# Expert tokens gathered in transposed form, and weights loaded into five once-used places

## What was changed

The gather writes the tokens already transposed: a 128-column piece of `xn_moe` is stationary and the one-hot matrix (96 or 64 columns) is moving, and VectorE copies the result with one or two copies in place of 8 or 12 transposes. The PSUM banks are shared out anew. The once-used places become five: the areas of the two gain rows and of `y_main` and `y_sum` are filled with the loads 19 and 20 first. The final gain is loaded later, during expert 6.

```diff
-            gain_moe = sb(s, "gain_moe", [P, D], F32)
-            gain_out = sb(s, "gain_out", [P, D], F32)
-            y_main = sb(s, "y_main", [SLOT_TOKENS, D], F32)
-            y_sum = sb(s, "y_sum", [SLOT_TOKENS, D], F32)
+            gains = sb(s, "gains", [P, 2 * D], F32)
+            y_area = sb(s, "y_area", [P, 2 * D], F32)
...
-        ONCE = 3
+        ONCE = 5
...
-        LIGHT_GATE, LIGHT_UP = 5, 4
+        LIGHT_GATE, LIGHT_UP = 6, 7
...
-        TOKEN_BANKS = (6, 7)
...
+        def token_banks(e):
+            return (4, 5) if light(e - 1) else (6, 7)
+        def token_width(e):
+            return LIGHT_TOKENS if light(e) else SLOT_TOKENS
...
-                return (raw_more[:, 2], raw_more[:, 1], xn_out.rearrange("p t d -> p (t d)"))[n - RING]
+                return (raw_more[:, 2], raw_more[:, 1], xn_out.rearrange("p t d -> p (t d)"), gains[:],
+                        y_area[:])[n - RING]
...
-        MAIN_BANKS = [6, 7, 2, 3, 0, 1]
+        MAIN_BANKS = [4, 5, 2, 3, 0, 1]
...
+                    elif n in (RING + 3, RING + 4):
+                        sp.wait_ge(gained, TAIL_GAINED - 1)
...
-            pool.dma_start(gain_out[:], norm_final.partition_broadcast(P)).then_inc(moe_in, 16)
...
+                    if e == E - 2:
+                        pool.wait_ge(freed, p * ALL_LEFT + gone(*LOADS[RING + 3]))
+                        pool.sem_inc(pool_link, 1)
+                        pool.dma_start(gain_out, norm_final.partition_broadcast(P)).then_inc(moe_in, 16)
...
-            def token_rows(p, e):
-
+            def gather_tokens(p, e):
+
+                width = token_width(e)
+                each = KT if light(e) else 4
                 pe.wait_ge(onehot_ready, p * ONE_HOTS + 2 * (e + 1))
                 if e == 1:
                     pe.wait_ge(xn_ready, TT + LRU_NORMED + 3)
-                if packed(e):
-                    outs = [(QUARTERS[2 * h + b], TOKEN_BANKS[0], b, h) for h in range(2) for b in range(LIGHT_BLOCKS)]
-                    rounds = [outs]
-                else:
-                    rounds = [[(QUARTERS[b], TOKEN_BANKS[h], b, h) for b in range(LIGHT_BLOCKS if light(e) else BLOCKS)]
-                              for h in range(2)]
-                for outs in rounds:
+                if light(e - 1) and not light(e - 2):
+                    pe.wait_ge(main_ready, p * MAIN_DONE + 6 * normals_before[e - 1])
+                for a in range(KT):
+                    cols = slice(a % each * width, (a % each + 1) * width)
                     for t in range(TT):
-                        for rows_q, bank, b, h in outs:
-                            mm = tile(rows_q, bank, slice(0, BANK), onehot[:, t, QUARTERS[b]],
-                                      xn_moe[:, t, h * BANK:(h + 1) * BANK], start=t == 0, stop=t == TT - 1)
+                        mm = pe.matmul(psum[:, token_banks(e)[a // each], cols], xn_moe[:, t, a * P:(a + 1) * P],
+                                       onehot[:, t, 0:width], start=t == 0 and a % each == 0, stop=t == TT - 1,
+                                       skip_group_check=True)
                 mm.then_inc(tokens_ps, 1)
...
-            def transpose_tokens_of(p, e):
-
-                to_xg = gathered[e % 2]
+            def copy_tokens_of(p, e):
+
+                width = token_width(e)
+                each = KT if light(e) else 4
                 dve.wait_ge(tokens_ps, p * (E - 1) + e)
...
-                for to in range(4):
-                    for b in range(LIGHT_BLOCKS if light(e) else BLOCKS):
-                        ins = dve.transpose(to_xg[QUARTERS[to], :, QUARTERS[b]], rows_of[QUARTERS[b], :, QUARTERS[to]])
+                for h in range(KT // each):
+                    ins = dve.tensor_copy(gathered[e % 2][:, each * h:each * (h + 1), 0:width],
+                                          psum[:, token_banks(e)[h], 0:each * width].rearrange("p (a b) -> p a b", b=width))
                 return ins
```

More of the change, by code:

```diff
@@ L158, in trunk @@
             xg_odd = sb(s, "xg_odd", [P, KT, SLOT_TOKENS], F32)
+        gain_moe, gain_out = gains[:, 0:D], gains[:, D:2 * D]
+        y_main, y_sum = y_area[0:SLOT_TOKENS, 0:D], y_area[0:SLOT_TOKENS, D:2 * D]
         NO_ROW = E * SLOT_TOKENS
@@ L347, in trunk @@
         assert len(RING_PLACES) == RING
-        ONCE = 3
+        ONCE = 5
         m_landed = [sem(f"m_landed{n}") if part else landed[s] for n, (s, part) in enumerate(RING_PLACES)]
-        m_landed += w_in_then_once[0:ONCE]
+        m_landed += w_in_then_once + [sem("y_area_landed")]
         freed = sem("freed")
@@ L542, in flushed_before @@
             return sum(light(k) and not light(k - 1) for k in range(1, e))
-        TOKEN_BANKS = (6, 7)
-        def packed(e):
-            return light(e) and light(e - 1)
+        def token_banks(e):
+            return (4, 5) if light(e - 1) else (6, 7)
+        def token_width(e):
+            return LIGHT_TOKENS if light(e) else SLOT_TOKENS
         def light_bank(e):
@@ L688, in trunk @@
         ONCE_GONE = max(gone(*LOADS[i]) for i in (RING, RING + 1))
+        GAINS_IN = 32
         FLUSHES = flushed_before(E)
@@ L709, in before_ring @@
             if n >= RING:
-                return 1
+                return 1 if n < RING + len(w_in_then_once) else 0
             s, part = RING_PLACES[n]
@@ L799, in pass_loads @@
                             sp.wait_ge(added, p * 8)
+                        elif n == RING + 3:
+                            sp.wait_ge(moe_in, p * 16 + GAINS_IN)
+                        elif n == RING + 4:
+                            sp.wait_ge(y_stored, p * STORED + ROWS_CLEARED)
                         elif over > ALL_LEFT:
@@ L936, in _ @@
             pool.dma_start(wr[:], moe_w_router[0].rearrange("(k p) e -> p k e", p=P)).then_inc(moe_in, 16)
-            pool.dma_start(gain_moe[:], norm_ffn[1].partition_broadcast(P)).then_inc(moe_in, 16)
-            pool.dma_start(gain_out[:], norm_final.partition_broadcast(P)).then_inc(moe_in, 16)
+            pool.dma_start(gain_moe, norm_ffn[1].partition_broadcast(P)).then_inc(moe_in, 16)
             pool.memset(ones[:], 1.0).then_inc(const, 1)
@@ L990, in _ @@
                     if not light(e):
-                        pool.dma_start(y_rows[row:row + SLOT_TOKENS, :], y_sum[:]).then_inc(y_stored, 16)
+                        pool.dma_start(y_rows[row:row + SLOT_TOKENS, :], y_sum).then_inc(y_stored, 16)
                     else:
@@ L2086, in normal_expert @@
                         if (m, w) == (3, 0):
-                            token_rows(p, e + 1)
+                            gather_tokens(p, e + 1)
                         if w == 0:
@@ L2778, in _ @@
             residual(0)
-            dve.wait_ge(moe_in, 48)
+            dve.wait_ge(moe_in, GAINS_IN)
             dve.tensor_tensor(wr_gain[:], wr[:], par[:, MOE_GAIN:MOE_GAIN + KT].unsqueeze(2).broadcast_to([P, KT, E]),
@@ L2785, in _ @@
             dve.wait_ge(rstd_ready, MOE_ROOTS + 1)
-            dve.scalar_tensor_tensor(out=xn_moe[:, 0], in0=res[:, 0], scalar=rstd[:, 0:1], in1=gain_moe[:],
+            dve.scalar_tensor_tensor(out=xn_moe[:, 0], in0=res[:, 0], scalar=rstd[:, 0:1], in1=gain_moe,
                                      op0=ALU.mult, op1=ALU.mult).then_inc(xn_ready, 1)
@@ L2997, in next_tokens @@
             def next_tokens(p, e):
-                transpose_tokens_of(p, e + 1).then_inc(xg_v, 1)
+                copy_tokens_of(p, e + 1).then_inc(xg_v, 1)
             def normal_expert(p, e):
@@ L3077, in _ @@
                 dve.wait_ge(added, p * 8 + 12)
+                dve.wait_ge(moe_in, p * 16 + (GAINS_IN + 16))
             dve.wait_ge(squared, TAIL_SQUARES + 1)
```

## The computation

```python
def swiglu(h, w_gate, w_up, w_down):
    return (jax.nn.silu(h @ w_gate) * (h @ w_up)) @ w_down

def moe_swiglu(h, w_router, w_gate, w_up, w_down):   # h: 1 x 256 x 1024
    xt = h.reshape(T, D)
    logits = (xt @ w_router).astype(jnp.float32)      # 8 experts
    top_val, top_idx = lax.top_k(logits, TOP_K)       # TOP_K = 2
    gates = jax.nn.softmax(top_val, axis=-1)
    ...
    # expert e, on its own tokens xb: weights 1024 x 3584, 1024 x 3584, 3584 x 1024
    swiglu(xb, w_gate[e], w_up[e], w_down[e])
    ...
    y = jnp.zeros((T, D), h.dtype).at[tok_sorted].add(contrib)

reference: h = h + moe_swiglu(rmsnorm(h, norm_ffn[1]), ...); return rmsnorm(h, norm_final)
```

## Baseline

| what | value |
|---|---|
| median of 3 runs | 1264.91 us (1264.68 to 1265.42) |
| profiled execution: its own time, its span | 1264.92 us, 1263.2 us |
| PE busy, DVE busy, ACT busy, POOL busy | 1224.9, 613.0, 272.2, 80.2 us |
| granted PE clock, mean | 0.996 |
| HBM read over the span | 428.09 MB |
| GB/s in the slices from 379 to 568 us (31.6 us each) | 412, 381, 374, 306, 364, 422 |
| GB/s in the slices from 568 to 1137 us | 424 to 426 |
| GB/s in the last four slices (from 1137 us) | 394, 425, 425, 244 |

### Its profile

The page is one execution under the profiler, slowest core; times in us unless marked ns, Lnnn a source line. Parts: engine busy times, 40 slices in busy tenths (PEclk is TensorE's granted clock), DMA queues, the critical chain, the costliest instruction groups (busy, mean ns, idle before and its releaser), DMA issues.

```text
span 1263.2 us, 23858 instructions
## 1 busy us (share of the span) xinstructions
PE 1224.9 (97%) x9890; PEld 616.7 (49%) x9890; DVE 613.0 (49%) x1390; ACT 272.2 (22%) x416; POOL 80.2 (6%) x118
## 2 busy tenths in 40 slices
PE   9999999999999999999899999779999999999978
PEld 5878888888898533334233332223333333333323
DVE  5988665555788443534243431404353342335443
ACT  4874333444596200010000010000001000100101
POOL 2402111111001000000000000000000000000010
PEclk9999999999999999999999999999999999999999
DMA  8827555556349998999999999999999999999995
GB/s 296 291 82 256 200 200 184 183 197 199 119 164 412 381 374 306 364 422 426 426 425 426 426 426 425 426 426 426 425 426 426 425 426 426 425 424 394 425 425 244
DMA packets 86057, 435.18 MB, mean 345 GB/s; under 512 B 7187, under 2 KB 18277, under 8 KB 42693
## 3 DMA queue, kind: packets, MB, share of 16 engines
q1 hardware_dynamic: 83232, 424.96, 83.8%
q0 software_dynamic: 2656, 8.77, 2.0%
q10 hardware_dynamic: 68, 0.02, 0.0%
HBM read 428.09 MB, written 5.24 MB: 343 GB/s over the span
## 4 chain that ended last, share of the span: by engine, by line
PE 86%; DMA 9%; SPq 3%; DVE 1%; ACT 1%; issue 0%; DVEq 0%; ACTq 0%
PE psum L1917 53%; PE psum L473 9%; PE psum L475 9%; PE psum L474 9%; DMA raw_more<-in_moe_up_wide 6%; SPq L825 3%; DMA raw_more<-in_moe_w_down 2%; PE psum L1422 1%; PE psum L1923 1%; DMA raw<-in_mla_w_in 1%; PE psum L1568 0%; PE psum L1577 0%; PE psum L1595 0%; DVE hid L2846 0%; PE psum L1869 0%
## 5 line engine op out<-in xcount | busy, mean ns | idle before, releaser
L1917 PE MATMUL psum<-raw,hT 128*32 128x512 f32 x1088 | 317.5, 593 | 5.6 <-DMA raw<-in_moe_w_down 5.6
L1917 PE MATMUL psum<-raw_more,hT 128*32 128x512 f32 x1264 | 301.3, 593 | 6.3 <-DMA raw_more<-in_moe_w_down 6.2
L1917 PE MATMUL psum<-raw_more,xg 128*32 128x512 f32 x1872 | 271.8, 595 | 6.9 <-DMA raw_more<-in_moe_up_wide 3.2
L1917 PE MATMUL psum<-raw_more,xg_odd 128*32 128x512 f32 x1344 | 188.9, 593 | 5.5 <-DMA raw<-in_moe_up_last 4.3
L1917 PEld LDWEIGHTS psum<-raw_more,xg 128*32 128x32 f32 x1872 | 77.6, 110 | 175.2 <-issue 169.3
L2870 DVE STREAM_TRANSPOSE hT<-hid 32x128 f32<-32x128 f32 x420 | 127.5, 304 | 6.5
L1917 PE MATMUL psum<-raw,xg 128*32 128x512 f32 x792 | 122.4, 592 | 3.1 <-DMA raw_more<-in_moe_up_wide 1.6
L450 DVE TENSOR_TENSOR w_lo<-raw,w_hi 128x2048 fp32r<-128x2048 f32 (+1 forms) x50 | 112.5, 2267 | 26.5 <-ACT w_hi L444 26.4
L1375 ACT ACTIVATE hid<-psum 96x1024 f32<-96x1024 f32 (+1 forms) x20 | 18.3, 913 | 444.1 <-PE psum L1917 444.1
L1917 PEld LDWEIGHTS psum<-raw_more,xg_odd 128*32 128x32 f32 x1344 | 56.3, 109 | 112.9 <-issue 98.9
L1917 PE MATMUL psum<-raw,xg_odd 128*32 128x512 f32 x672 | 106.3, 601 | 3.8 <-DMA raw<-in_moe_up_last 3.2
(11 more groups left out here) (411 smaller groups left out, 1481.0 us busy)
## 6 DMA issues: line engine op xcount, KB each, us to landing
raw_more<-in_moe_up_wide SPq DMA_DIRECT2D x69, 1024.0 KB, 21.7
raw_more<-in_moe_gate_wide SPq DMA_DIRECT2D x62, 1024.0 KB, 20.6
raw_more<-in_moe_w_down SPq DMA_DIRECT2D x61, 1024.0 KB, 25.4
raw<-in_moe_w_down SPq DMA_DIRECT2D x51, 1024.0 KB, 23.9
raw<-in_moe_gate_wide SPq DMA_DIRECT2D x34, 1024.0 KB, 22.4
raw<-in_moe_up_wide SPq DMA_DIRECT2D x26, 1024.0 KB, 19.7
raw<-in_ffn_w_gate SPq DMA_DIRECT2D x14, 1024.0 KB, 5.1
raw<-in_ffn_w_up SPq DMA_DIRECT2D x14, 1024.0 KB, 5.5
```

What stands on the lines that cost most here:

```text
L1917: return pe.matmul(psum[rows_q, bank, cols], stationary, moving, start=start, stop=stop, tile_position=(0, rows_q.start), skip_group_check ...
```

## A guess before measuring

The expert stage was taken as bound in turn by weight transfers and matrix engine, the transfers from 540 us. Places nothing, gathers about zero, late gain mostly absorbed: +0.1 us on 1264.9 us, predicted 1265.0 us, range 1261.5 to 1267.5 us.

## Timing with the edit

Change in run time: +0.17%.

| | before | after |
|---|---|---|
| median of 20 runs | 1265.16 us | 1267.49 us |
| lowest to highest | 1263.73 to 1267.43 us | 1266.44 to 1268.34 us |
| ratio after / before, 95% interval | | 1.0017 (1.0010 to 1.0023) |
| profiled execution: its own time, its span | 1264.92, 1263.2 us | 1266.44, 1264.7 us |

The kernel became slower by 0.17%, 2.2 us (1.3 to 2.9 us). The profiled executions differ by 1.5 us.

The account below looks back on a forecast made before the run.

Parts of the forecast that it names:

- lead of 4.9 us: Expert stage: the two new places' 2.1 MB, 4.9 us at 426 GB/s, count nothing; they are empty by about 483 us.
- the term of the gathers: First gather and those of experts 5, 6, 7: -0.3 + 0.2 + 0.2 - 0.3 us on the path, about zero.
- the pause of the transfers at 1137 to 1168 us: Slice 36: a 2.4 us pause takes most of the late final gain's 0.5 MB, 1.2 us of bandwidth.
- The way to slower that was named: A record costs 0.17 us, each gather 2.0 us dearer, four on the path: 1272.8 us; slower by over 0.2%: 0.14.
- VectorE's transposes: The 32-square transposes that leave VectorE were not what ended a wait; no size given.

## Looking back

### Why the prediction held, and where its terms were off

The prediction was 1265.0 us, no measurable change, with a range from 1261.5 to 1267.5 us. The time was 1267.49 us, 0.01 us inside the top of the range, and that it fell inside is luck. That nothing can be measured was wrong, since a loss of 0.17% can be (1.0010 to 1.0023 times the time of before). The sum came out near because everything in it is small; two of its terms were too low, both to the same side.

The main cause is two small costs that both end on the path. First, the transposed gather is dearer on the matrix engine by 0.4 to 0.5 us an expert. With the gather alone changed the kernel took 1.0015 times the time of before (1.0006 to 1.0024), 1.9 us or 1.4 us by the medians. The traces put most of that ahead of 600 us: by then the four kernels with the new gather had moved 0.6 to 0.8 MB less than the kernel before, 1.4 us or more at 425 GB/s, and two others with the old one 0.1 MB less. Second, 0.5 MB for the final gain now travels at 1085 us, behind which too little slack is left. Four more such transfers cost 1.1 to 1.3 us each. With the gain loaded at 484 us instead, in a pause of the transfers, the changed kernel took 1265.34 us, 1.0004 times that of before, against 1.0017.

Point by point:

- That the two new once-used places give no lead of 4.9 us was right. They are empty before the ring of sixteen is full for the last time ahead of the saturated stretch. After the change 1.3 MB more had been moved by 480 us, and 0.1 MB more by 490 us. The places with the late gain and the old gather gave 1.0005 (0.9996 to 1.0014), where 4.9 us of lead less 1.2 us would have been 0.9971. That they give nothing at all isn't shown by the times. With the new gather and no late gain, the kernel with the two places (its gain loaded at 484 us) took 1.3 us less than the one without them (its gain loaded before the expert stage).
- The step that failed is the term of the gathers, "-0.3 + 0.2 + 0.2 - 0.3, about zero" (it adds up to -0.2 us). It took four gathers to be on the path, the first and those for experts 5, 6 and 7. For two of them that is borne out: 3.4 us more in the first gather cost 3.8 us (2.4 to 5.2), and 3.4 us more in the one for expert 6 cost 2.2 us (0.9 to 3.3). What was wrong is the size of each. The light gathers were priced at 3.2 us, by their 64 columns; they took 3.71 us, as 96 columns did (3.74 us). All of them issue 32 records at 0.116 us each, so the width of the moving operand didn't set the time. And the gather of before was priced by four whole rounds, 3.5 us. It left one or two quarters of the array free, and records of the next products start in them: in the trace of before the round behind the gather begins at 510.45 us, while the last two gather records start at 510.87 us. The difference was +0.4 us each, not -0.3 and +0.2: 0.4 for the first plus two thirds of 0.45 + 0.45 + 0.4 is 1.3 us, an estimate near the 1.4 us measured by the medians. The total fits, but its parts don't. By the transfers 1.4 us is lost by 600 us, where this account has 0.4 us, and only 0.1 to 0.3 MB (0.2 to 0.7 us) between 1000 and 1200 us, where it has 0.9 us. Why the first stretch costs more than the first gather's 0.4 us stays open.
- The Trainium skill, TensorE: Matmul & The Clock Gate, section LDWEIGHTS, puts the load of the stationary operand at about P / 1.2 ns for P columns. For the 128 columns here that is an estimate of 107 ns. The step from record to record agrees in kind: 116 ns at 64 and at 96 moving columns. But the duration of one such load is 186 to 192 ns in the trace, and 106 to 111 ns at 32 columns, where the rule has 27 ns, so for durations the measurement decides. By the rule 32 records of a light gather would be 3.4 us, an estimate, and with the measured step they are 3.7 us.
- The other step that failed is that the pause of the transfers at 1137 to 1168 us takes most of the late 0.5 MB. The dip isn't an idle queue: the loads in it still took 10 to 15 us to land and the DMA share is 0.98 (391 GB/s). It does take something: with four more transfers sent at 1085 us it rose from 394 to 426 GB/s, 0.8 of their 2.1 MB. Yet the time moved by 1.1 to 1.3 us for each. The traces show the rest behind 1245 us, where the last loads came in over a longer thin stretch (254 against 125 GB/s from 1245 to 1255 us). So the late transfer cost about its whole 1.2 us.
- The Trainium skill, DMA: Bandwidth & Descriptors, section Issuing engines are not separate DMA queues, says that transfers started by different engines run on the same 16 DMA engines and interleave. The trace agrees: with the gain's transfer from GpSimd on its way (1085 to 1100 us) the total stayed at 425 GB/s, so what it took the weights went without.
- The way to slower that was named, 0.17 us a record as in the last 32 one-hot records of before, didn't occur. That record stood in a stretch where the granted clock was 0.68; the gathers in mid-stage run at 1.00 and took 0.116 us a record.
- VectorE's transposes went (64 of 32x256 between 560 and 1240 us, 28.4 us of its time, for ten copies, 5.5 us in all). That they had ended no wait on the path was forecast, and the kernel with the new gather alone did get slower, not faster.

What stays open: the gathers (1.3 to 1.9 us) and the late gain (1.2 us) together come to 2.5 to 3.1 us, the change lost 2.2 us (1.3 to 2.9). The pair of the two places and the gain that isn't sent before the stage, which may give up to the 1.3 us above, would close that gap; no run has one without the other. The expert stage starts at 423.6 to 424.2 us in the four traces with the gain not loaded early, and at 423.9 to 425.0 us in the four with it; a few tenths of a microsecond may come back there, but the two ranges overlap. The later gather that counts by two thirds has put the transfers behind by its whole 3.4 us (1.6 MB) at 1200 us; why the last loads make up for part of that wasn't settled either.

### What to carry to other kernels

A further buffer that is used once gives lead only if the stream is still short of it when the limit turns from the compute engine to the transfers; if the ring is full again after the buffer was used up, its lead is gone. When a stream is saturated nearly to its end, price every small transfer on another queue at its bytes over the rate, and put it into a pause ahead of the saturated stretch. To find where a small loss arises, compare the bytes moved up to fixed times, as the chain of waits alone doesn't tell. And before a packed product is replaced by one on the full array, price it by the distance between its neighbours' starts, not by its number of rounds.

### What the runs showed of the hardware that was not expected

- Full-array float32 products with 128 stationary columns, each with a stationary operand of its own, follow each other at 0.116 us a record with 64 and with 96 moving columns alike.
- A dip of the transfers from 426 to 391 GB/s went with a DMA share of 0.98, so the share alone doesn't tell a full stream from a thin one. In the dip of the kernel before, loads landed in 10 to 15 us (1135 to 1150 us), against 25 to 27 us at 580 to 600 us.
- The last 32 records took 5.43 us in the trace of before, at a mean granted clock of 0.68 (between the two levels, 1.2 and 2.4 GHz), and 3.81 us at 1.00 (2.4 GHz) in the trace after. In the 17 us ahead of them the engine had done the same in both, busy for 12.38 and for 12.28 us with 124 and 125 records. Of the eight traces the two with 3.81 us are those of the whole change and of its copy with the gain at 484 us; what made the clock fall in the other six isn't shown. It can't be seen in the time: from the last landing to the end of the span it is 12.9 us in both traces. These are the two traces, before and then after:

```profile
1240.17:1257.17 17.00, 12.38 (x124) 3.07 (x117) 7.78 (x19) 2.66 (x8) 0.69 (x3) 1.00 0.42 177
1257.17:1262.57 5.40, 5.40 (x32) 5.27 (x32) 3.02 (x6) 1.06 (x3) 1.02 (x2) 0.68 0.52 194
```

```profile
1241.70:1258.70 17.00, 12.28 (x125) 2.96 (x113) 7.68 (x19) 2.67 (x8) 0.69 (x3) 1.00 0.38 157
1258.70:1264.10 5.40, 3.80 (x32) 3.64 (x32) 3.02 (x6) 1.13 (x3) 1.02 (x2) 1.00 0.52 194
```
